# A diffusion trunk's projections: 512 + 130 columns instead of 386 + 256, and another order of the matmuls

### What is the reference?

```python
for i in range(DEPTH):                                   # DEPTH = 4, D_MODEL = 1024, D_FF = 2816
    h = modulate(rmsnorm(x, norm_mix[i]), sh1, sc1)
    if kind == 0:
        q, k, v = qkv_proj(h, attn_w_qkv[j], ...)        # 16 heads, 4 KV heads of 64
        # latents: blocks of 128 queries see the block before, their own, the one after, and 128 cached keys
        o = latent_attention(axial_rope(q), axial_rope(k), v, ctx_k_cache[:, j], ctx_v_cache[:, j], sink)
        mix = o @ attn_w_o[j]                            # context tokens: context_attention
    elif kind == 1: mix = pool_mix(h, pool_w[j], pool_scale[j])
    else:           mix = fourier_mix(h, fnet_w[j])
    x = x + g1 * mix
    h = modulate(rmsnorm(x, norm_ffn[i]), sh2, sc2)
    u = conv(h @ w_in)                                   # 1024 -> 2 x 2816
    x = x + g2 * ((silu(gate) * val) @ w_out)
```

### What was edited?

The shift columns go to columns 512 and 513, so that the 512 latents fill one bank, and the other 130 columns (2 shifts, 128 context tokens) stand in the second bank. In each contraction tile the narrow matmul of the second bank now comes ahead of the wide ones with the same weights. The three pieces of a residual update become two. In attention, the last block of queries, which has no block after it, has its 256 own keys at columns 128 to 384 of the scores and its cached keys at 0 to 128, so that its masking and softmax span 384 columns and not 512; the mask table gets 128 more columns for that.

```diff
-LAT0, CTX0 = 1, 514
+LAT0, CTX0 = 0, 514
 NT = 642
-TAIL = 256
-MAIN = NT - TAIL
+MAIN = 512
+TAIL = NT - MAIN
...
-SHIFT_AT = (0, CTX0 - 1)
-SHIFTS = slice(0, CTX0, CTX0 - 1)
+SHIFT_AT = (MAIN, MAIN + 1)
+SHIFTS = slice(MAIN, CTX0)
...
-        KEYS = ((128, 384), (0, 384), (0, 384), (0, 256), (128, 256))
-        BLOCKS = ((1, 2, 3), (0, 1, 2, 3), (0, 1, 2, 3), (0, 1, 3), (1,))
+        KEYS = ((128, 384), (0, 384), (0, 384), (128, 384), (128, 256))
+        FIRST_KEYS = (0, 0, 1, 2, 4)
+        CACHED = (384, 384, 384, 0)
+        SPAN = ((128, 512), (0, 512), (0, 512), (0, 384), (128, 256))
+        BLOCKS = ((1, 2, 3), (0, 1, 2, 3), (0, 1, 2, 3), (0, 1, 2), (1,))
...
                 main, wide = ps[:, 2 * par, 0:MAIN], ps[:, 2 * par + 1, :]
                 wh, wl = w_hi[par][:, kk, :], w_lo[par][:, kk, :]
+                low, high = b[:, 1, 0:MAIN], b[:, 0, 0:MAIN]
                 if plain:
-                    for n, (w, part) in enumerate(((wh, 0), (wh, 1), (wl, 0))):
-                        pe.matmul(main, w, b[:, part, 0:MAIN], start=(first and n == 0), stop=(last and n == 2))
-                        mm = pe.matmul(wide[:, 0:TAIL], w, b[:, part, MAIN:NT], start=(first and n == 0),
-                                       stop=(last and n == 2))
-                    return mm
-                pe.matmul(main, wh, b[:, 0, 0:MAIN], start=first, stop=False)
-                pe.matmul(main, wh, b[:, 1, 0:MAIN], start=False, stop=False)
-                pe.matmul(wide, wh, b[:, :, MAIN:NT], start=first, stop=last, skip_group_check=True)
-                pe.matmul(main, wl, b[:, 0, 0:MAIN], start=False, stop=last)
-                return pe.matmul(wide[:, 0:TAIL], wl, b[:, 0, MAIN:NT], start=False, stop=last,
-                                 skip_group_check=True)
+                    pe.matmul(wide[:, 0:TAIL], wh, b[:, 1, MAIN:NT], start=first, stop=False)
+                    pe.matmul(wide[:, 0:TAIL], wh, b[:, 0, MAIN:NT], start=False, stop=False)
+                else:
+                    pe.matmul(wide[:, 0:2 * TAIL], wh, b[:, :, MAIN:NT], start=first, stop=last, skip_group_check=True)
+                pe.matmul(main, wh, low, start=first, stop=False)
+                pe.matmul(main, wh, high, start=False, stop=False)
+                pe.matmul(wide[:, 0:TAIL], wl, b[:, 0, MAIN:NT], start=False, stop=last, skip_group_check=not plain)
+                return pe.matmul(main, wl, high, start=False, stop=last)
...
-                for at, n, src, cnd in ((LAT0, MAIN - LAT0, ps[:, 2 * par, LAT0:MAIN], 0),
-                                        (MAIN, LAT0 + LAT - MAIN, end[:, 0:LAT0 + LAT - MAIN], 0),
-                                        (CTX0, CTX, end[:, CTX0 - MAIN:NT - MAIN], 1)):
-                    if at == MAIN:
+                for at, n, src, cnd in ((LAT0, LAT, ps[:, 2 * par, :], 0), (CTX0, CTX, end[:, CTX0 - MAIN:TAIL], 1)):
+                    if cnd:
...
-                        lo, hi = KEYS[nb]
-                        hi = 512 if nb < 4 else hi
+                        lo, hi = SPAN[nb]
```

More of the change, by code:

```diff
@@ L166, in build @@
             rope_sin = sb("rope_sin", [P, LAT], F32, a)
-            band = sb("band", [P, 512], F32, a)
+            band = sb("band", [P, 640], F32, a)
             swapped = sb("swapped", [P, LAT], F32, a)
@@ L489, in _ @@
                             nb, tile = WORK[w - w0]
-                            end = KEYS[nb][1] if nb == 4 else 512
+                            end = SPAN[nb][1]
                             head = 8 * (tile // 4) + tile % 4
@@ L493, in _ @@
                                 pool.wait_ge(exp_made, 2 * (w - 2))
-                            if nb == 4:
+                            if end < 512:
                                 pool.wait_ge(t_done, 2 * (w - 2))
@@ L701, in scores @@
                             lo, hi = KEYS[nb]
-                            first = TOKEN_BLOCKS[nb] + lo - P
+                            first = TOKEN_BLOCKS[FIRST_KEYS[nb]]
                             mm = pe.matmul(out[:, lo:hi], q, qkv[rows, K0 + ga, first:first + hi - lo],
@@ L705, in scores @@
                             if nb < 4:
-                                mm = pe.matmul(out[:, 384:512], q, ck[rows, ga, :], start=True, stop=True)
+                                mm = pe.matmul(out[:, CACHED[nb]:CACHED[nb] + P], q, ck[rows, ga, :],
+                                               start=True, stop=True)
                             mm.then_inc(s_done, 1)
@@ L730, in values @@
                                 kv = slice(HD * (2 * ga + hd), HD * (2 * ga + hd + 1))
-                                v = cv[:, kv] if b == 3 else v_tok[:, nb - 1 + b, kv]
+                                own = KEYS[nb][0] <= b * P < KEYS[nb][1]
+                                v = v_tok[:, FIRST_KEYS[nb] + b - KEYS[nb][0] // P, kv] if own else cv[:, kv]
                                 mm = pe.matmul(out_bank(layer, w)[HD * hd:HD * hd + HD, :], v,
@@ L1476, in masked @@
                                 out=prob[w % 3][:, hd, lo:hi], in0=ps[:, 2 * (w % 2) + hd, lo:hi],
-                                in1=band[:, lo:hi], scale=1.0, scalar=-3e38, op0=ALU.add, op1=ALU.max,
+                                in1=band[:, (0 if nb == 3 else P) + lo:(0 if nb == 3 else P) + hi], scale=1.0, scalar=-3e38, op0=ALU.add, op1=ALU.max,
                                 accum_out=st[:, 0:1]))
@@ L1627, in shape_constants @@
     q, k = np.arange(P)[:, None], np.arange(P)[None]
-    band = np.zeros((P, 512), f)
-    band[:, 0:128] = np.where(k >= q, 0.0, NEG)
-    band[:, 256:384] = np.where(k <= q, 0.0, NEG)
+    band = np.zeros((P, 640), f)
+    band[:, 128:256] = np.where(k >= q, 0.0, NEG)
+    band[:, 384:512] = np.where(k <= q, 0.0, NEG)
     pool = np.zeros((4, P, POOL_COLS), f)
```

### What does the profiler show before the change?

How to read it: one execution, slowest core, us unless ns; L and a number is a source line. 1 busy time by engine, 2 the same in 40 slices (tenths; PEclk the granted TensorE clock), 3 DMA queues, 4 the chain that set the end, 5 groups by cost and what they waited for, 6 DMA issues and landing times.

```text
span 2803.6 us, 45744 instructions
## 1 busy us (share of the span) xinstructions
PE 2705.3 (96%) x17088; PEld 2448.3 (87%) x17088; DVE 1691.4 (60%) x3134; ACT 1259.5 (45%) x2205; POOL 123.9 (4%) x146
## 2 busy tenths in 40 slices
PE   6989999999998999999899999999998999999999
PEld 5966898998998899989879889998997789999999
DVE  3788467547736773565433775477467947754772
ACT  3478355324425552343323553244245935532441
POOL 1000100000011000000101000000100010000000
PEclk9999999999999999999899999999999999999999
DMA  6233244233421442343202433343221012222222
GB/s 262 60 110 121 84 150 143 93 126 129 139 72 68 135 149 92 137 137 120 75 1 68 137 134 110 108 143 136 67 83 43 2 46 61 75 87 63 70 84 79
DMA packets 62466, 280.35 MB, mean 100 GB/s; under 512 B 7392, under 2 KB 9568, under 8 KB 49632
## 3 DMA queue, kind: packets, MB, share of 16 engines
q1 hardware_dynamic: 62304, 278.05, 29.3%
HBM read 274.87 MB, written 3.15 MB: 99 GB/s over the span
## 4 chain that ended last, share of the span: by engine, by line
PE 80%; DVE 11%; ACT 4%; issue 3%; DMA 1%; DVEq 0%; SPq 0%; ACTq 0%; POOL 0%
PE ps L517 17%; PE ps L515 14%; PE ps L516 13%; PE ps L518 13%; PE ps L519 9%; PE ps L629 3%; PE ps L732 2%; PE ps L718 2%; PE ps L831 2%; ACT conv_out L1144 1%; DVE conv_out L1568 1%; DVE conv_out L1566 1%; PE ps L703 1%; PE ps L576 1%; DVE prob L1475 1%
## 5 line engine op out<-in xcount | busy, mean ns | idle before, releaser
L517 PE MATMUL ps<-h,w_hi 128*128 128x512 f32 x1768 | 701.2, 397 | 0.0
L515 PE MATMUL ps<-h,w_hi 128*128 128x386 f32 x1768 | 612.9, 347 | 11.5 <-DVE h L1271 4.9
L516 PE MATMUL ps<-h,w_hi 128*128 128x386 f32 x1768 | 603.5, 341 | 0.0
L518 PE MATMUL ps<-h,w_lo 128*128 128x386 f32 x1768 | 599.5, 339 | 0.0
L901 ACT ACTIVATE tail_low<-ps 128x256 f32<-128x256 f32 x281 | 107.3, 382 | 926.5 <-PE ps L519 926.5
L519 PE MATMUL ps<-h,w_lo 128*128 128x256 f32 x1768 | 503.7, 285 | 0.0
L519 PEld LDWEIGHTS ps<-h,w_lo 128*128 128x128 f32 x1768 | 334.1, 189 | 79.8
L1200 DVE TENSOR_TENSOR w_lo<-w_raw,w_hi 128x1024 fp32r<-128x1024 f32 (+1 forms) x288 | 377.8, 1312 | 31.4 <-ACT w_hi L896 26.8
L515 PEld LDWEIGHTS ps<-h,w_hi 128*128 128x128 f32 x1768 | 339.6, 192 | 42.1 <-issue 28.6
L896 ACT ACTIVATE w_hi<-w_raw 128x1024 fp32r<-128x1024 f32 (+1 forms) x288 | 323.5, 1123 | 42.1 <-DVE x L1363 21.6
L1363 DVE SCALAR_TENSOR_TENSOR x<-ps,mods,x 128x385 f32<-128x385 f32 (+2 forms) x102 | 58.1, 581 | 462.6 <-PE ps L519 440.3
(11 more groups left out here) (149 smaller groups left out, 3677.5 us busy)
## 6 DMA issues: line engine op xcount, KB each, us to landing
ada_w<-in_ada_w SPq DMA_DIRECT2D x90, 1024.0 KB, 5.6
w_raw<-in_w_in SPq DMA_DIRECT2D x176, 512.0 KB, 3.6
w_raw<-in_w_out SPq DMA_DIRECT2D x64, 704.0 KB, 4.1
w_raw<-in_w_qkv SPq DMA_DIRECT2D x24, 512.0 KB, 3.6
w_raw<-in_w_o SPq DMA_DIRECT2D x16, 512.0 KB, 3.6
first_w<-in_ada_w SPq DMA_DIRECT2D x6, 1024.0 KB, 14.6
w_raw<-in_w_fnet SPq DMA_DIRECT2D x8, 512.0 KB, 3.6
x<-in_x SPq DMA_DIRECT2D x1, 2568.0 KB, 10.4
```

Of the source, the lines that this page charges most:

```text
L515: pe.matmul(main, wh, b[:, 0, 0:MAIN], start=first, stop=False)
L516: pe.matmul(main, wh, b[:, 1, 0:MAIN], start=False, stop=False)
L517: pe.matmul(wide, wh, b[:, :, MAIN:NT], start=first, stop=last, skip_group_check=True)
L518: pe.matmul(main, wl, b[:, 0, 0:MAIN], start=False, stop=last)
```

### How long did it take before?

| | |
|---|---|
| time before, median of 3 runs | 2808.68 us (2802.61 to 2809.1) |
| the profiled execution: time, span | 2805.35 us, 2803.6 us |
| TensorE matmuls (PE) busy | 2705.3 us, 96% |
| TensorE weight loads (PEld) busy | 2448.3 us, 87% |
| VectorE (DVE) busy | 1691.4 us, 60% |
| ScalarE (ACT) busy | 1259.5 us, 45% |
| chain that ended last | PE 80%, DVE 11%, ACT 4%, issue 3% |
| mean granted clock of TensorE | 0.984 |
| plain form, 386-column matmuls with the high weights (two per tile) | 88 + 48 |

### What happened to the run time?

The edit cost 3.6% of the run time.

The changed kernel took 2907.59 us (2906.19 to 2908.46) beside 2807.64 us for the kernel before: a ratio of 1.0359, 95% interval 1.0341 to 1.0377, so about 100 us slower. TensorE's mean granted clock was 0.985 in the profiled execution, against 0.984 before, so the clock isn't what changed.

The account below looks back on a forecast made before the run. TensorE was taken to bound the kernel where the change acts; about +109 us for 1768 + 660 tiles, about +10 us for 68 plain tiles and a 4 us credit made +115 us, so 2924 us, range 2870 to 2975.

Parts of the forecast that it names:

- TensorE bounds the stage: In the projection loop, a tile's five matmuls follow each other without a gap, about 0.88 us; the other engines have slack.
- the columns stay at 1926 a tile: Projection tiles: 386 + 386 + 512 + 386 + 256 and 260 + 512 + 512 + 130 + 512 both 1926; by columns alone nothing moves.
- The price of a load: TensorE's weight loads: about 0.112 us from load to load; 256 columns just cover it, 130 columns (some 0.065 us) don't.
- The rise of a tile: Projection tiles: 0.12 + 3 x 0.23 + 0.112 = 0.922 us, some 0.045 more; over 1768 + 660 tiles about +109 us.
- That of the plain form: 68 plain-form tiles: three exposed loads each, some +0.14 us a tile, about +10 us.
- The rival in which the load stays hidden behind the narrow matmul: Projection tiles stay at 0.88 us, time about 2800 us; not slower: faster 0.05, within 0.3% 0.06.
- the other one, of a lower rate per column: The projections' narrow matmul runs slower per column; at 0.2 us it costs some 200 us more; no chance of its own.
- The sum: Whole kernel: about +109 us, about +10 us and a 4 us credit, together +115 us.
- the credit for the lighter work of VectorE and ScalarE: Residual updates one piece less, last query block's softmax a quarter less; mostly off the path, 4 us credited.

### Why the prediction held

The main cause: every matmul of the projections has its own weight load, one load takes about 0.11 us, and in the traces it starts with the one matmul ahead of it and not before. A 130-column matmul lasts 0.06 us, so in each of 2428 contraction tiles about 0.05 us of the next load is exposed. With the split of 386 and 256 put back, and the new order of the matmuls, the latents from column 0 and the narrower softmax kept, the kernel took 2797.81 us beside 2803.91 us of the kernel before, where the whole change had made it 3.6% slower. Making the narrow low-weight matmul 64 columns wide left the time at 2903.4 us (1.0362 of the kernel before beside it), and 192 columns at 2912.93 us (1.0397), against 2907.59 us (1.0359) with 130. So what fills the gap is not the matmul's columns. That it is the load is read from the load records, which start 108 ns apart there at all three widths; no run left a load out or changed its size.

- That TensorE bounds the stage and that the columns stay at 1926 a tile held: the chain of waits after the change runs over TensorE for 92% of the span, and 260 + 512 + 512 + 130 + 512 columns took longer than the same 1926 before.
- The price of a load was taken from matmuls of 2 columns, 0.112 us from load to load. The trace after shows 60 ns for the narrow matmul and 282 - 233 = 49 ns of wait in the wide one behind it, 109 ns together; with 64 columns it was 29 + (313 - 233) = 109 ns, with 192 columns 88 + (256 - 233) = 111 ns. Reading a load's cost from the distance of loads behind nearly empty matmuls, and not from its recorded 0.19 us, was the step that carried the prediction. The Trainium skill ("TensorE: Matmul & The Clock Gate", section "LDWEIGHTS (loading the stationary operand)") puts a load at its number of columns over 1.2, in ns, whatever the rows; for 128 columns that is an estimate of 107 ns. The trace agrees, with 109 to 111 ns, where the granted clock was 1.00; at 0.50 loads started 213 to 214 ns apart in the kernel before.
- The rise of a tile was put at 0.045 us and is 0.048 (882 to 930 ns by medians of the starts). That of the plain form, which a stage's last unit uses, was put at 0.14 us in each of 68 tiles and is 0.137 (889 to 1026 ns).
- The rival in which the load stays hidden behind the narrow matmul fell with the result. So did the other one, of a lower rate per column: 66 columns less saved nothing.
- The sum was some 15 us too high: +115 us were forecast and about +100 came. The term that was mis-sized is the credit for the lighter work of VectorE and ScalarE, 4 us, set by no row and with most of the saving taken to be off the path. By the medians of the starts the matmuls should have cost 2428 x 48 ns + 68 x 137 ns = 126 us, so some 25 us came back. All start-to-start times of the projections' matmuls grew by 110 us, 16 less than that, and those of TensorE's other matmuls fell by another 9.
- Of the 16 us in the projections 9 can be read: the idle time ahead of a tile's first matmul fell from 11.5 + 4.1 us before to 6.6 us. With 386 and 256 columns put back it was 11.1 + 4.0 us, so this comes with the new split. VectorE, which makes the operands, then has longer tiles to do it in and less to do (1637.9 us busy, against 1684.7 us with the old split put back); which of the two counts, and where the other 7 us come from, stays open.
- Of the 9 us outside the projections 6.7 came with the old split put back too (526.0 to 519.3 us). There the two attention stages, from the first score matmul to the last value matmul, went from 140.8 and 120.6 us to 138.3 and 117.5 us, and with the whole change to 138.6 and 116.7 us. As that run has the old tails of 256 columns, cheaper tails aren't what shortens those stages. The last query block's narrower softmax is the likely reason, but it was not run alone.

### What carries over to other kernels?

When columns are divided among matmuls that each load their own weights, look at what each matmul covers of the next load and not at the columns alone: the same 1926 columns in five matmuls took 0.88 us with the narrowest at 256 columns and 0.93 us with one at 130. Find the narrowest matmul of the stream and compare its start-to-start time with the distance of two loads behind nearly empty matmuls; below that, narrower is no faster and wider costs next to nothing. Changing the order doesn't help, as the wait only moves to whichever matmul follows the narrow one.

### What did the runs show of the hardware beyond that?

The wait for a weight load doesn't appear as idle time. The 512-column matmul that waits behind the 130-column one is recorded as started (0.06 us after its load began, while the load is recorded with 0.19 us) and its record is longer, 446 ns against 396 to 399 for the same shape; TensorE's matmuls even look busier, 97% against 96%, while the kernel is 3.6% slower. What gives the wait away is a group of the same shape with a longer mean, and the falling share of the weight loads, from 87% to 81% of the span, as their records of 189 ns follow each other closely more often, and overlap. The Trainium skill ("TensorE: Matmul & The Clock Gate", section "Architectural detail: the array is 16× 32×32, not 1× 128×128") says that a matmul can begin before its weight load is complete. The records here agree, with those 0.06 and 0.19 us; how much of the early start is real work no run here shows.

The price of a load goes with TensorE's granted clock. In the kernel before, at 844.80 to 846.60 us, the granted clock was 0.50, the lower of its two levels (1.2 GHz), and ten loads stood in front of matmuls of one column:

```profile
844.67 2.21 PEld L576 LDWEIGHTS ps<-ones,sq_sum 128*128 128x128 f32 x10 [4.06 <-POOL sq_sum L480]
```

From the second on these start 213 to 214 ns apart. The ten loads in front of 2-column matmuls at 103.96 us, where the granted clock was 1.00, took 1.20 us, about 112 ns from load to load. So a load isn't a fixed time.
